# Score matmuls issued ahead of values products, with input loads, norms and one rotary product rearranged

**Profiler page.** How to read it: one execution, slowest core, us unless ns; L and a number is a source line. 1 busy time by engine, 2 the same in 40 slices (tenths; PEclk the granted TensorE clock), 3 DMA queues, 4 the chain that set the end, 5 groups by cost and what they waited for, 6 DMA issues and landing times.

```text
span 2790.2 us, 36054 instructions; the slowest of 8 cores (2768.5 to 2790.2 us)
## 1 busy us (share of the span) xinstructions
PE 2527.2 (91%) x12244; PEld 1104.9 (40%) x12244; DVE 1755.5 (63%) x2140; ACT 1363.8 (49%) x1956; POOL 787.7 (28%) x743
## 2 busy tenths in 40 slices
PE   3899898999999999989888888889889999999997
PEld 1344443444444444444232332234334444444443
DVE  2638464875576387468778587875397638755742
ACT  2342434543344344445777557768854435523432
POOL 0000101431243134210566125651024213312430
PEclk9899999999999999999999999999999999999999
DMA  9654445437766767670020100105034584387457
GB/s 210 120 106 79 83 77 87 76 61 135 123 113 107 128 118 124 111 143 12 16 31 4 27 1 1 31 1 106 9 68 76 99 158 68 65 156 157 76 90 159
DMA packets 72164, 238.05 MB, mean 85 GB/s; under 512 B 7984, under 2 KB 9520, under 8 KB 71984
## 3 DMA queue, kind: packets, MB, share of 16 engines
q0 software_dynamic: 55280, 205.02, 43.5%
q1 hardware_dynamic: 16704, 30.72, 3.4%
HBM read 426.03 MB, written 14.68 MB: 158 GB/s over the span
## 4 chain that ended last, share of the span: by engine, by line
PE 73%; issue 8%; DVE 7%; ACT 6%; DMA 6%; SPq 0%; POOL 0%; ACTq 0%; DVEq 0%; POOLq 0%
PE ps L712 37%; PE ps L643 20%; ACT ev L968 4%; PE ps L879 3%; DMA wsl<-wdn 3%; PE ps L973 3%; DVE ev L804 2%; PE ps L964 2%; PE ps L676 1%; DVE ps L1010 1%; DMA wsl<-win 1%; DMA h<-x_in 1%; PE ps L899 1%; PE ps L576 1%; PE ps L988 1%
## 5 line engine op out<-in xcount | busy, mean ns | idle before, releaser
L712 PE MATMUL ps<-u,wsl 128*128 128x512 bf16 x4608 | 1023.1, 381 | 28.9 <-DVE ev L804 19.9
L804 DVE SCALAR_TENSOR_TENSOR ev<-ps,par,ev 128x1023 f32<-128x1023 f32 (+1 forms) x528 | 664.7, 1279 | 217.2 <-ACT zb L798 127.4
L643 PE MATMUL ps<-ra,wsl 128*128 128x512 bf16 x2880 | 666.7, 383 | 25.0 <-DMA wsl<-wdn 13.4
L712 PEld LDWEIGHTS ps<-u,wsl 128*128 128x128 bf16 x4608 | 446.0, 98 | 583.0 <-issue 67.5
L794 ACT ACTIVATE ev<-ps,par 128x1024 f32<-128x1024 f32 x264 | 293.7, 1113 | 292.9 <-PE ps L712 289.0
L809 POOL TENSOR_TENSOR ra<-ev 128x1024 bf16<-128x1024 f32 x132 | 314.2, 2381 | 408.5 <-DVE ev L804 318.2
L643 PEld LDWEIGHTS ps<-ra,wsl 128*128 128x128 bf16 x2880 | 280.4, 98 | 371.6 <-issue 50.2
L968 ACT ACTIVATE ev<-ps 128x1024 bf16<-128x1024 f32 x336 | 332.0, 1022 | 132.6 <-PE ps L964 123.4
L973 PE MATMUL ps<-ev,ra 128*128 128x512 bf16 x672 | 200.4, 379 | 80.5 <-ACT ev L968 78.3
L998 POOL TENSOR_TENSOR ev<-ev 128x512 f32<-128x512 f32 x192 | 224.2, 1168 | 131.4 <-ACT ev L968 113.5
L807 ACT ACTIVATE ev<-ev 128x1024 f32<-128x1024 f32 x132 | 139.4, 1057 | 199.3 <-DVE ev L804 198.5
(11 more groups left out here) (100 smaller groups left out, 2114.9 us busy)
## 6 DMA issues: line engine op xcount, KB each, us to landing
wsl<-wup POOLq DMA_DIRECT2D x132, 512.0 KB, 6.1
wsl<-wdn POOLq DMA_DIRECT2D x96, 704.0 KB, 8.1
wsl<-modw POOLq DMA_DIRECT2D x41, 512.0 KB, 6.6
wsl<-win POOLq DMA_DIRECT2D x24, 768.0 KB, 8.4
h<-x_in SPq DMA_DIRECT2D x48, 256.0 KB, 12.8
h_out<-h SPq DMA_DIRECT2D x48, 256.0 KB, 8.1
wsl<-wqk POOLq DMA_DIRECT2D x30, 256.0 KB, 5.5
wsl<-wout POOLq DMA_DIRECT2D x24, 256.0 KB, 9.8
```

Source lines behind the costliest of these rows:

```text
L643: ins = e.matmul(psv(b), w3[:, k, :], rhs_fn(k, ct), start=(k == 0), stop=(k == nk - 1))
L712: ins = e.matmul(psv(T, ct * 512, 512), w3[:, kc, lo:lo + 128], ud[:, kc, ct * 512:(ct + 1) * 512], start=(kc == 0), stop=(kc == KC - 1))
L804: return e.scalar_tensor_tensor(out=dst, in0=src, scalar=fck(j, s, c), in1=dst, op0=ALU.mult, op1=ALU.add)
```

**Starting point.**

| | before |
|---|---|
| median of three executions | 2793.36 us |
| profiled execution, its time | 2791.29 us |
| span of its slowest core | 2790.2 us |
| TensorE busy | 2527.2 us (91%) |
| VectorE busy | 1755.5 us (63%) |
| ScalarE busy | 1363.8 us (49%) |
| GpSimd busy | 787.7 us (28%) |
| chain that ended last | PE 73%, issue 8%, DVE 7%, ACT 6%, DMA 6% |

**Task.**

```python
def modulate_norm(h, g, shift, scale):
    return rms_norm(h, g) * (1.0 + scale) + shift

def gated_residual(h, y, g, gate):
    return h + gate * rms_norm(y, g)

for i in range(2):                       # mod_ctx, mod_lat = silu(c) @ mod_w[i] + mod_b[i], split in six
    u = modulate_norm(h, norm_mix_pre[i], s1, sc1)
    if i == 0:
        y = short_conv_mixer(u, conv_w_in, conv_k, conv_w_out)   # W_out(B * conv3(C * (W_in u)))
    else:                                # latents: rotary on q, k; keys = 512 cached + 2048 own
        q, k, v = qkv_heads(u, ...)      # 8 query heads, 2 key heads, head size 128, RMS norm on q and k
        y = block_attention(rope_2d(q), concat(cache_k, rope_2d(k)), concat(cache_v, v)) @ attn_w_o
    h = gated_residual(h, y, norm_mix_post[i], g1)
    u = modulate_norm(h, norm_ffn_pre[i], s2, sc2)
    f = conv_ffn(u, ffn_w_up[i], ffn_conv[i], ffn_w_down[i])     # (silu(g) * up) @ w_down
    h = gated_residual(h, f, norm_ffn_post[i], g2)
```

**Modification.**

- In attention the score matmuls get a `prio` lower by 40, so that the scheduler takes them before older values products that can start at the same time. `SHARE` moves the two ones-matmul pairs to the end of a job.
- All of the first unit's input is asked for at the start (before: one half). The inputs of the second and third units are asked for six tiles at a time, as the input projection of the unit before advances. The rotary matrix is loaded later.
- The pre-norm computes `h * rstd` first (a plain product) and then scale and shift in one operation (before: `h * scale * rstd` in one and the shift in another). In the first norm, and in one of layer 1, every second scale and shift goes to ScalarE; the first norm's products go into the larger EV pool.
- Modulation parts 2, 3, 4 are loaded into free places of `ra` and no longer through the ring of weight slots; each comes one conv stage later than before or at another point of it, and part 5 in the first feed-forward.
- The cosine product of the rotary step runs on GpSimd.
- In the conv output projection the first three matmul groups are cut after six of eight.

```diff
--- before.py
+++ after.py
@@ -34,8 +34,10 @@
 
 RES = "dve"
 MUL = "pool"
-SHARE = "PDPDPDEPDE"
+SHARE = "PDPDPDPDEE"
+COS = "pool"
 LATE = 60
+EARLY = 40
 
 
 def c_act(n, ptr=0):
@@ -466,8 +468,7 @@
                     c0 = ui * 1024 + ct * 512
                     P.dma("sp", h[:, kc, c0:c0 + 512], x_in[:, kc, c0:c0 + 512], 262144,
                           reads=list(after), writes=[("h", kc, 2 * ui + ct)])
-        load_x(0, cts=(0,))
-        P.dma("sp", rrot_t[:], rrot, 65536, writes=["rrot"])
+        load_x(0)
         P.op("dve", lambda e: e.memset(ones, 1.0), writes=["ones"])
         P.op("dve", lambda e: e.memset(ones32_t[:], 1.0), writes=["ones32"])
         P.op("act", lambda e: e.activation(out=silu_t[:], in_=par[:, P_CVEC:P_CVEC + 16], func=AF.Silu),
@@ -562,7 +563,7 @@
                 return [("ra", 2 * (8 + kc) + ct) for kc in range(KC)]
             return [("u", kc, ct) for kc in range(KC)]
 
-        def norm_gen(U, l, ai, bpart, alt=False):
+        def norm_gen(U, l, ai, bpart, alt=False, first=False, split=False):
             mv, cf = mvs[l], cfs[l]
             ud = u_alt if alt else u
             for ct in range(2):
@@ -570,6 +571,7 @@
                 ht = 2 * U.ui + ct
                 ss = Tile(PB, 1)
                 for kc in range(KC):
+                    assert ("h", kc, ht) in P.lastw
                     s = Tile(SQ, 1)
                     P.op("act", lambda e, s=s, kc=kc, hc=hc: e.activation(out=sqv(s), in_=h[:, kc, hc:hc + 512], func=AF.Square),
                          reads=[("h", kc, ht)], writes=[s], cost=c_act(512))
@@ -581,13 +583,21 @@
                 rstd(ss, rs, fbv, 512, D)
                 yield
                 for kc in range(KC):
-                    t = Tile(TM, 1)
-                    P.op("dve", lambda e, kc=kc, t=t, hc=hc, rs=rs: e.scalar_tensor_tensor(
-                        out=fbv(t), in0=h[:, kc, hc:hc + 512], scalar=cf[:, ai, kc, U.v:U.v + 1], in1=fbv(rs),
-                        op0=ALU.mult, op1=ALU.mult), reads=[("h", kc, ht), rs, ("coef", l, ai, U.v)], writes=[t], cost=c_dve(512))
-                    P.op("dve", lambda e, kc=kc, t=t, ct=ct: e.tensor_scalar_add(
-                        out=ud[:, kc, ct * 512:(ct + 1) * 512], in0=fbv(t), scalar1=mv[:, bpart * 8 + kc, U.v:U.v + 1]),
-                        reads=[t] + modk(l, bpart, U.v), writes=[UK(ct, alt)[kc]], cost=c_dve2(512))
+                    t = Tile(EV if first else TM, 1)
+                    tv = evv if first else fbv
+                    P.op("dve", lambda e, kc=kc, t=t, hc=hc, rs=rs, tv=tv: e.tensor_tensor(
+                        out=tv(t), in0=h[:, kc, hc:hc + 512], in1=fbv(rs), op=ALU.mult),
+                        reads=[("h", kc, ht), rs], writes=[t], cost=c_dve(512))
+                    A, B = cf[:, ai, kc, U.v:U.v + 1], mv[:, bpart * 8 + kc, U.v:U.v + 1]
+                    dst = ud[:, kc, ct * 512:(ct + 1) * 512]
+                    rk = [t, ("coef", l, ai, U.v)] + modk(l, bpart, U.v)
+                    if (first or split) and kc % 2:
+                        P.op("act", lambda e, t=t, tv=tv, A=A, B=B, dst=dst: e.activation(out=dst, in_=tv(t), func=AF.Identity, scale=A, bias=B),
+                             reads=rk, writes=[UK(ct, alt)[kc]], cost=c_act(512, 1))
+                    else:
+                        P.op("dve", lambda e, t=t, tv=tv, A=A, B=B, dst=dst: e.tensor_scalar(
+                            out=dst, in0=tv(t), scalar1=A, scalar2=B, op0=ALU.mult, op1=ALU.add),
+                            reads=rk, writes=[UK(ct, alt)[kc]], cost=c_dve2(512))
                     if kc % 2:
                         yield
 
@@ -634,6 +644,8 @@
                         wt = load_w(wsrc(m), nk * 128)
                     b = Tile(PA, 1)
                     cuts = [0, nk // 2, nk] if nk > 8 else [0, nk]
+                    if ci == 0 and m < 3 and nk == 8 and gi == 1 and l == 0:
+                        cuts = [0, 6, 8]
                     if ci == 0 and m < 3 and nk > 8:
                         cuts = [0, nk // 2, nk - 2, nk]
                     for k0, k1 in zip(cuts[:-1], cuts[1:]):
@@ -897,8 +909,8 @@
                 P.dma("sp", so, lambda: evv(Y), 262144, reads=[Y], is_output=True)
                 return
             P.op("pe", lambda e: e.matmul(psv(b), rrot_t[:], evv(Y), start=True, stop=True), reads=[Y, "rrot"], writes=[b], cost=c_mm(1, 512, 4))
-            P.op("dve", lambda e: e.tensor_tensor(out=evv(X), in0=evv(Y), in1=tab[:, 0, ct * 512:(ct + 1) * 512], op=ALU.mult),
-                 reads=[Y] + TK, writes=[X], cost=c_dve(512))
+            P.op(COS, lambda e: e.tensor_tensor(out=evv(X), in0=evv(Y), in1=tab[:, 0, ct * 512:(ct + 1) * 512], op=ALU.mult),
+                 reads=[Y] + TK, writes=[X], cost=c_dve(512) if COS == "dve" else c_pool(512))
             P.op("dve", lambda e: e.tensor_tensor(out=evv(Y), in0=psv(b), in1=tab[:, 1, ct * 512:(ct + 1) * 512], op=ALU.mult),
                  reads=[b] + TK, writes=[Y], cost=c_dve(512))
             P.op("dve", lambda e: e.tensor_tensor(out=dst, in0=evv(Y), in1=evv(X), op=ALU.add), reads=[Y, X], writes=dk, cost=c_dve(512))
@@ -961,9 +973,10 @@
                     sb_ = Tile(PA, 2)
                     pt = Tile(EV, 1)
                     for x, (k0, vch) in enumerate(two):
-                        P.op("pe", lambda e, sb_=sb_, k0=k0, v3=v3, j=j, q_ap=q_ap, x=x: e.matmul(
+                        o = P.op("pe", lambda e, sb_=sb_, k0=k0, v3=v3, j=j, q_ap=q_ap, x=x: e.matmul(
                             v3(psv(sb_, x * 512)), kt[:, j, k0:k0 + 128], q_ap, start=True, stop=True),
                             reads=KK(j, k0, 128) + qk, writes=[sb_], cost=c_mm(1, 512))
+                        o.prio -= EARLY
                     ptv = lambda lo=0, n=1024, pt=pt: evv(pt, 0, 512).bitcast(BF16)[:, lo:lo + n]
                     P.op("act", lambda e, sb_=sb_, ptv=ptv: e.activation(out=ptv(), in_=psv(sb_, 0, 1024), func=AF.Exp, scale=att_scale),
                          reads=[sb_], writes=[pt], cost=c_act(1024), table="le")
@@ -1033,23 +1046,33 @@
             return proj_post_gen(U, 1, 1, KC, lambda m: wo[m], rhs_a, AK, ypos=YP[("wo", U.name)])
 
         run(mod_gen(0, [1, 0], homes=[0, 2, 4, 6, 16, 18, 20]))
-        load_x(0, after=[("modT", 0, 1, 3, 0)], cts=(1,))
-        run(norm_gen(S0, 0, 0, 0, alt=True))
-        load_x(1, after=[("coef", 0, 0, 0)])
-        run(weave(conv_in_gen(S0, True), chain(mod_gen(0, [2]), norm_gen(S1, 0, 0, 0), mod_gen(0, [3])), 3.2))
-        load_x(2, after=[("ra", 2 * 2)])
+        run(norm_gen(S0, 0, 0, 0, alt=True, first=True))
+        HM = [16, 18, 20, 16]
+
+        def loading(gen, ui):
+            for i, _ in enumerate(gen):
+                for n in range(6 * i, min(16, 6 * i + 6)):
+                    ct, kc = n // 8, n % 8
+                    c0 = ui * 1024 + ct * 512
+                    P.dma("sp", h[:, kc, c0:c0 + 512], x_in[:, kc, c0:c0 + 512], 262144,
+                          reads=[("ra", 2 * i)], writes=[("h", kc, 2 * ui + ct)])
+                yield
+            if ui == 1:
+                P.dma("sp", rrot_t[:], rrot, 65536, writes=["rrot"])
+
+        run(weave(loading(conv_in_gen(S0, True), 1), chain(norm_gen(S1, 0, 0, 0), mod_gen(0, [2], HM)), 3.3))
         run(conv_out_gen(S0))
-        run(weave(conv_in_gen(S1, False), chain(norm_gen(PU, 0, 0, 0, alt=True), mod_gen(0, [4])), 2.9))
+        run(weave(loading(conv_in_gen(S1, False), 2), chain(norm_gen(PU, 0, 0, 0, alt=True), mod_gen(0, [3], HM)), 3.3))
         run(conv_out_gen(S1))
-        run(weave(conv_in_gen(PU, True), chain(norm_gen(S0, 0, 2, 3), mod_gen(0, [5])), 2.9))
+        run(weave(conv_in_gen(PU, True), chain(mod_gen(0, [4], HM), norm_gen(S0, 0, 2, 3)), 3.2))
         run(conv_out_gen(PU))
-        for U, nxt, side in ((S0, lambda: norm_gen(S1, 0, 2, 3), []), (S1, lambda: norm_gen(PU, 0, 2, 3), [0, 1, 2]),
+        for U, nxt, side in ((S0, lambda: norm_gen(S1, 0, 2, 3), [5]), (S1, lambda: norm_gen(PU, 0, 2, 3), [0, 1, 2]),
                              (PU, lambda: norm_gen(S0, 1, 0, 0), [3, 4, 5])):
-            run(weave(ffn_in_gen(U, 0), mod_gen(1, side), 0.75))
+            run(weave(ffn_in_gen(U, 0), mod_gen(0 if U is S0 else 1, side), 0.75))
             run(weave(ffn_out_gen(U, 0), nxt(), 1.3))
         run(attn_in_gen(S0, True, False))
         attn_setup()
-        run(norm_gen(S1, 1, 0, 0))
+        run(norm_gen(S1, 1, 0, 0, split=True))
         run(attn_in_gen(S1, True, True))
         run(attend_gen(S1))
         run(weave(wo_gen(S1), norm_gen(S0, 1, 0, 0), 1.3))
```

**Estimate beforehand.** No engine was full, but VectorE, nearest at 81 of 100 us, was taken to set attention's new floor. Gains of 43 + 20 + 5 = 68 us off 2793 gave 2725 us, range 2692 to 2770.

**Outcome.** Faster: a run takes 3.8% less time than it did.

The kernel became faster by more than was forecast: the ratio to the kernel before is 0.9621 (95% interval 0.9593 to 0.9649), about 106 us less. The changed kernel's other two took 2684.05 and 2689.36 us, 2686.7 in the middle. The forecast was 2725 us, with a range of 2692 to 2770.

The account below looks back on a forecast made before the run.

Parts of the forecast that it names:

- 43 us for attention on the latent units: Latent attention: scores issued ahead cut a job from 13.7 to about 12.3 us; 32 jobs give back about 43 us.
- 20 us for the start and the conv stages: First 480 us: most of 18.1 us of weight waits removed, start shortened by early norm products; 20 us in all.
- 5 us for the cosine product: Rotary step: moving it takes about 0.69 us off VectorE for each of 40 heads' halves, partly on the chain; 5 us.
- the 18.1 us in which TensorE visibly waited for input-projection weights: First 480 us: loading later activations in pieces and modulation weights outside the ring should remove most of this wait.
- VectorE rise from 81% to 90% busy: Latent attention: VectorE, nearest to full, sets the new floor; at 90% busy a job takes about 12.3 us.
- scores ahead would only move the wait: Attention, strongest way to miss: VectorE and ScalarE already the limit, and the start gains nothing; about 2785 us, no separate chance.
- the 32 latent jobs: Attention over latent tokens: the 32 jobs, 13.7 us each before, on which the 43 us was counted.
- norm products made before the coefficients exist: Start of the kernel: claimed to shorten the start further; no size of its own, inside the 20 us.
- asking for all the first input at once delays the start by a few us: Start of the kernel: claimed to help the squares but delay the first modulation weights by a few us.

Follow-up runs that it names:

- the attention part alone: Kernel before with only EARLY = 40, the new SHARE and the cosine product on GpSimd: 2733.89 to 2737.83 us, ratio 0.9783.

**Why the forecast was short: the conv stages by a factor of two, the attention stage by a quarter.**

The forecast summed 43 us for attention on the latent units, 20 us for the start and the conv stages, and 5 us for the cosine product, 68 us in all. About 106 us came off. By stages, the start and the conv stages gave 38 us where 20 was forecast. The stage around the latent units' attention gave 59.7 us where 48 (43 and 5) was forecast. The stages behind it gave 6.3 us, where nothing was counted.

**The main causes.** Two parts of the change carry most of it. With the scores no longer issued ahead the changed kernel took 2740.6 us, not 2686.7: 54 us. With the modulation weights back in the ring of weight slots it took 2726.3 us: 40 us. The loads, norms and modulation weights together are worth at most about 50 us, since the attention part alone, put into the kernel before, gave 2737 us; 8.7 of the 50 lie behind attention, where that kernel once waits 10.4 us for a GpSimd product, a wait of at most 0.6 us in the other two.

**The step that failed: 20 us for the start and the conv stages.** From the first input projection to the third output projection the kernel took 387.8 us before and 331.0 after, 56.8 us less; the later start took back 9.2 us and the stages behind 9.5, which leaves 38. The forecast counted the 18.1 us in which TensorE visibly waited for input-projection weights, and little else. Two things were missed.
- It took the wait as the whole price. In these stages TensorE of the slowest core was idle for 35.2 us before and for 3.5 after, and it was busy for 357.2 us and for 330.2 with nearly the same matmuls. Its granted clock was 0.88, 0.96 and 0.97 before, 24.6 us of clock in all, and 1.00, 1.00 and 0.99 after. With the ring alone put back, waits of 19.5 us for these weights returned, the clock fell to 0.95, 0.97 and 0.92, and the kernel lost 40 us. The Trainium skill, TensorE: Matmul & The Clock Gate, HAM oscillation — how this bites in real kernels, describes waits for DMA that throttle TensorE again, so that the next work starts at the lower clock. The trace agrees: with the second half of the first input asked for late, TensorE stopped for it, and its mean clock was 0.58 to 0.86 in the four stretches of 20 us from that stop on.
- It priced the first input as a matter of the DMA engines alone. With only its second half asked for late again, the first projection started 10 us sooner (52.5 against 62.4 us), yet the stage behind it took 125.7 us, not 89.5, and the kernel 2713.3 us. ScalarE waited 33.0 us for input there: first for the second half, without which TensorE had no work beyond its first 24 matmuls, and then for the next unit's, whose squares stood in its order ahead of a copy TensorE needed. With the input of each later unit asked for in one burst it waited 14.4 us for input and the kernel took about 2702 us.

Undone one at a time, the free places for modulation weights, the whole first input at the start, and the later inputs in pieces cost 40, 27 and 16 us, 83 in sum, against the 50 or less that loads and norms are worth together. So they don't add. Each of them by itself lengthens the first conv stage, to 101.1, 125.7 and 104.2 us from 89.5.

**Too small, and for a reason the trace doesn't bear out: 43 us for attention on the latent units.** From the first score matmul to the first output projection the two units took 222.1 and 221.3 us before, 203.7 and 196.8 after: 42.9 us less. That this meets the forecast is luck, since three score matmuls of the first unit now run ahead of its last projection, so that its stretch begins earlier. From the last projection matmul to the first output projection it was 452.3 us for both units before and 393.0 after, 59.3 us less, nearly all that the stage lost; the stretches ahead of it, with the projections, take as long as they did (192.3 and 191.7 us). In the stretches read by job (one head with 512 queries), a job went from 13.7 to 12.0 us where 12.3 was forecast. And the reason was another: the forecast had VectorE rise from 81% to 90% busy and set the floor, and it stayed at 80%. The floor is the exponential and its handover: 118 of them took 116.8 us and waited 26.3 us, 1.21 us each, 12.1 us for the ten of a job, with the scores in turn waiting (12.5 us) for exponentials to free PSUM. That is read from the trace; no run changed the PSUM banks. What the forecast feared, that scores ahead would only move the wait, came in part: scores now wait, but the exponentials' wait fell from 42.1 us to 26.3.

Of the 59.7 us of that stage, 42.8 return when scores aren't ahead, and 5.2 when the cosine product goes back to VectorE (forecast: 5). Some 12 are left. The attention part alone, in the kernel before, gives the whole of it (59.9), so they belong to the order of the ones-matmul pairs, which was not changed by itself, or to the edits acting together; which of the two is not shown.

**Left out of the sum: the stages behind.** Scores ahead also gave 10.9 us behind that stage: 4.7 us in the context unit's attention, 6.6 in the feed-forward input projection and 3.1 on the way to it, less 3.4 ahead of that attention; the forecast counted only the 32 latent jobs. Later stages took some of this back, so 6.3 us were left.

**Too hopeful: norm products made before the coefficients exist.** With the first input halved as before and the new norm kept, the first projection started at 52.5 us, against 53.2 in the kernel before: 0.7 us. **Too mild: asking for all the first input at once delays the start by a few us.** It was 9.9 us (62.4 against 52.5), and not by way of the modulation weights: TensorE's first wait for them was 11.2 us with all the input asked for at once and 12.3 with half. The squares of the second half now stand ahead of the first projection, and the last of its input came at 50.8 us.

**What stays open.** The 9.5 us that the stages between the conv layers and attention took back (254.3 us, not 244.6, from the first feed-forward output projection to the second) were not taken apart; modulation part 5 moved there, but no run tested it.

**What to carry to other kernels.**

Price a stall of TensorE by the length of its stage and the granted clock behind it, not by the wait alone: bringing back 19.5 us of waits for weights here cost twice that. Where the order on an engine is fixed, look at what stands behind an operation that waits for data; a load asked for too late can stop more than its own consumer, and here asking early was worth a later start. Where two engines hand a buffer to and fro, issue the producer ahead as far as buffers allow, and expect the handover, not the fullest engine, to be the next floor. When two versions are compared from one instruction to another, check that the change hasn't moved that instruction against the work around it.

**What the hardware showed that was not expected.**

- TensorE ran without one fall of its clock from 62 to 271 us on the changed kernel, with all eight cores at work, and lost 24.6 us of clock in the same three stages before. By the Trainium skill, TensorE: Matmul & The Clock Gate, Terms, the penalty is the throttled time times the share of clock withheld. The trace agrees: by that rule these stages lost 24.6 us before and 1.2 after, 23.4 us less, and TensorE's busy time in them fell by 27.1 us.
- The cosine product takes 1.27 us on GpSimd (the median of 40, 1.257 us at least) and 0.684 us on VectorE. Moving it to an engine nearly twice as slow still shortened the stage by 5.2 us.
